# Filter generator products in three half-precision parts instead of one fp32 product

### Which function is being tuned?

```python
def _hyena_filters(length, w1, b1, w2, b2, w3, b3, w4, freq):
    ...
    hdn = jnp.sin(fr * (hdn @ w3.astype(f32) + b3.astype(f32)))     # (length, 64)
    filt = hdn @ w4.astype(f32)                                     # (length, 4 * 1024)
    ...
    return filt.reshape(length, HYENA_ORDER, 2, HYENA_WIDTH) * decay[:, None, None]

def _layer(x, ...):
    hn = _rms_norm(x, pre_g)
    proj = jnp.einsum('bsd,de->bse', hn, w_in)
    q, k, v, gate_a, u_hy, gate_h, merge = jnp.split(proj, _split_points(), axis=-1)
    ...
    filt = _hyena_filters(s, fw1, fb1, fw2, fb2, fw3, fb3, fw4, ffreq)
    zz = hx1.astype(f32) * _long_conv(hv, filt[:, 0, 0], filt[:, 0, 1], skip[0])
    zz = hx2.astype(f32) * _long_conv(zz, filt[:, 1, 0], filt[:, 1, 1], skip[1])
    ...
```

### What was edited?

The product of a filter pair becomes three half-precision products that add up in PSUM: high part times high part, high times low, low times high, on both row halves in turn. `h3` is kept as a high and a low half-precision part in the room of the fp32 tensor: ScalarE rounds the sine, VectorE subtracts. Each unit's block of `filt_w4` is loaded as fp32 into one buffer, ScalarE scales and rounds it (`early_hi`), VectorE makes the low part (`early_lo`), and two buffers hold the pairs of parts. VectorE does `early_lo` in the chunk before the one in which the unit begins, after the taps and ahead of the filter pairs' results. A power of two from the largest weight is the scale, and `gen_scale` takes it off again where the decay is multiplied in. The load of a block waits until the block before it has been split, the decay loads and the first pair wait for `h3`'s low part, and some loads are issued in another order.

```diff
--- before.py
+++ after.py
...
         H3_AT = ARENA - T // 2
-        h3 = part(T // 2, H3_AT)
+        h3 = part(T // 2, H3_AT).bitcast(FP16).rearrange("p (h c) -> p h c", h=2)
...
         f_max, f_all_max = wsc[:, SC:SC + 2], wsc[:, SC + 3:SC + 5]
-        f_scale, f_descale, f_negative, f_masked = (wsc[:, SC + 12 + i:SC + 13 + i] for i in range(4))
+        f_scale, f_descale, f_negative, f_masked, w4_scale, gen_scale = (wsc[:, SC + 12 + i:SC + 13 + i] for i in range(6))
         xt = grid(NT, D)
...
         early_short = [xt_words[:, 40 * FQ:48 * FQ].rearrange("p (n m) -> p n m", n=4), early_hs[1][:, 0:4, :]]
-        early_w4 = [part(2 * FQ) for _ in range(3)]
+        early_w4 = part(2 * FQ)
+        early_w4_16 = [part(2 * FQ).bitcast(FP16).rearrange("p (h c) -> p h c", h=2) for _ in range(2)]
         early_dec = [xt_words[:, 16 * FQ:24 * FQ], part(8 * FQ)]
...
-        LOADS = {7: (("w", 0), ("d", 0), ("w", 1), ("w", 2), ("d", 2), ("d", 1)), 8: (("w", 3),), 9: (("w", 4), ("d", 3), ("d", 4)),
+        def early_splits(c):
+
+            return [u for u in range(len(UNITS)) if SLOT0 - 1 + first_pair(u) // NSP == c]
+
+        LOADS = {6: (("w", 0),), 7: (("d", 0), ("d", 2), ("w", 1), ("d", 1)), 8: (("w", 2), ("w", 3)), 9: (("w", 4), ("d", 3), ("d", 4)),
                  10: (("w", 5), ("d", 5), ("w", 6), ("d", 6)), 11: (("w", 7),), 12: (("w", 8), ("d", 7), ("d", 8), ("w", 9)),
...
                 taps = ins["filt_w4"][0].rearrange("k (o e c) -> k o e c", o=2, e=2)
-                if u >= 3:
-                    sp.wait_ge(S["f_gen"], 2 * first_pair(u - 2))
+                if u >= 1:
+                    sp.wait_ge(S["w4_lo"], u)
                 for h in range(2):
-                    sp.dma_start(early_w4[u % 3][FHID * h:FHID * h + FHID, :].rearrange("p (e c) -> p e c", e=2),
-                                 taps[:, o, :, FQ * half:FQ * half + FQ]).then_inc(ld_w4[u % 3], 16)
+                    sp.dma_start(early_w4[FHID * h:FHID * h + FHID, :].rearrange("p (e c) -> p e c", e=2),
+                                 taps[:, o, :, FQ * half:FQ * half + FQ]).then_inc(ld_w4, 16)
...
                 if b == 7:
-                    sp.wait_ge(S["h_sin"], 3)
+                    sp.wait_ge(S["h_arg"], 4)
                     sp.wait_ge(S["b_stored"], 16)
...
                 pool.wait_ge(sums_out[n], 16 * NSUM // 2)
-            pool.wait_ge(S["h_sin"], 3)
+            pool.wait_ge(S["h_arg"], 4)
             pool.wait_ge(S["n_T"], 24)
...
                 if n == 0:
-                    pe.wait_ge(S["h_sin"], 3)
+                    pe.wait_ge(S["h_arg"], 4)
                 if m == 0:
-                    pe.wait_ge(ld_w4[u % 3], 32 * (u // 3 + 1))
+                    pe.wait_ge(S["w4_lo"], u + 1)
                 if n >= 2:
...
                 c = TOK0[UNITS[u][0]] // 2 + P * m
-                for h in range(2):
-                    r = slice(FHID * h, FHID * h + FHID)
-                    pe.matmul(ps[:, 2 * (n % 2) + h, :], h3[r, c:c + P], early_w4[u % 3][r, :], start=True, stop=True
-                              ).then_inc(S["f_gen"], 1)
+                for x, (a, b) in enumerate(((0, 0), (0, 1), (1, 0))):
+                    for h in range(2):
+                        r = slice(FHID * h, FHID * h + FHID)
+                        mm = pe.matmul(ps[:, 2 * (n % 2) + h, :], h3[r, a, c:c + P], early_w4_16[u % 2][r, b, :], start=(x == 0), stop=(x == 2))
+                        if x == 2:
+                            mm.then_inc(S["f_gen"], 1)
...
             pe.wait_ge(S["u_evac"], U_TILES)
-            pe.wait_ge(S["h_arg"], 3)
+            pe.wait_ge(S["h_arg"], 4)
             pe.wait_ge(S["f_gen_used"], 2 * NPAIR)
...
                 rows_, w = (FHID, T) if l < 2 else (P, T // 2)
-                dst = hid[0:FHID, :] if l < 2 else h3
+                dst = hid[0:FHID, :] if l < 2 else hid[:, 0:T // 2]
                 act.activation(dst, xt[0:rows_, 3:5, :].rearrange("p a c -> p (a c)")[:, 0:w], ACT.Sin).then_inc(S["h_sin"], 1)
+                if l == 2:
+                    act.wait_ge(S["h_sin"], 3)
+                    act.activation(h3[:, 0, :], hid[:, 0:T // 2], ACT.Copy).then_inc(S["h_sin"], 1)
+
+            def early_hi(u):
+
+                act.wait_ge(ld_w4, 32 * (u + 1))
+                if u == 0:
+                    act.wait_ge(S["f_maxed"], 3)
+                if u >= 2:
+                    act.wait_ge(S["f_gen"], 2 * first_pair(u - 1))
+                act.activation(early_w4_16[u % 2][:, 0, :], early_w4, ACT.Copy, scale=w4_scale).then_inc(S["w4_hi"], 1)
...
                     sine((c - 3) // 2)
+                for u_ in early_splits(c):
+                    early_hi(u_)
                 if c == 2:
...
                     op = dve.scalar_tensor_tensor(h.rearrange("p (e c) -> p e c", e=2), src.rearrange("p (e c) -> p e c", e=2),
-                                                  f_scale, d.to_broadcast([P, 2, FQ]), ALU.mult, ALU.mult)
+                                                  gen_scale, d.to_broadcast([P, 2, FQ]), ALU.mult, ALU.mult)
                     if t == 0:
...
                         chain(dve.memset(h[0:1, FQ:2 * FQ], 0.0))
-                        chain(dve.tensor_tensor(h[0:1, 0:FQ], src[0:1, 0:FQ], d[0:1, 0, :], ALU.add))
+                        chain(dve.tensor_scalar(h[0:1, 0:FQ], d[0:1, 0, :], f_scale[0:1, :], None, ALU.mult))
                         settle()
-                        op = dve.tensor_scalar(h[0:1, 0:FQ], h[0:1, 0:FQ], f_scale[0:1, :], None, ALU.mult)
+                        op = dve.scalar_tensor_tensor(h[0:1, 0:FQ], src[0:1, 0:FQ], gen_scale[0:1, :], h[0:1, 0:FQ], ALU.mult, ALU.add)
                     op.then_inc(S["f_gen_used"], 1)
...
                 chain(dve.memset(f_masked[0:1, :], 0.0))
-                settle()
+                power_of_two(dve, chain, settle, gen_scale, f_all_max[:, 0:1], 2.0 ** -14)
+                dve.reciprocal(w4_scale, gen_scale).then_inc(S["f_maxed"], 1)
+                chain(dve.tensor_tensor(gen_scale, gen_scale, f_scale, ALU.mult))
+                settle()
+
+            def early_lo(u):
+
+                if u == 0:
+                    dve.wait_ge(S["h_sin"], 4)
+                    dve.tensor_tensor(h3[:, 1, :], hid[:, 0:T // 2], h3[:, 0, :], ALU.subtract).then_inc(S["h_arg"], 1)
+                    dve.wait_ge(S["f_maxed"], 3)
+                dve.wait_ge(S["w4_hi"], u + 1)
+                dve.scalar_tensor_tensor(early_w4_16[u % 2][:, 1, :], early_w4, w4_scale, early_w4_16[u % 2][:, 0, :], ALU.mult,
+                                         ALU.subtract).then_inc(S["w4_lo"], 1)
...
                     argument((c - 2) // 2)
+                for u_ in early_splits(c):
+                    early_lo(u_)
                 for s in range(NSP):
...
```

More of the change, by code:

```diff
@@ L453, in build @@
             hn_saved u_ready u_evac u_mid u_tap u_conv h_mm h_arg h_sin b_mm b_rows b_stored b_copied a_ready a_evac
-            a_score a_max a_prob a_pT a_ptcopied a_ov a_oevac f_gen f_gen_used f_ge f_up f_pq f_maxed f_alled ld_bound ld_ke ld_ko ld_ftab16
+            a_score a_max a_prob a_pT a_ptcopied a_ov a_oevac f_gen f_gen_used f_ge f_up f_pq f_maxed f_alled ld_bound ld_ke ld_ko ld_ftab16 w4_hi w4_lo
             p_first p_hi p_lo f_r f_im f_y f_post
@@ L460, in build @@
         ot_out = [sem(f"ot_out{i}") for i in range(3)]
-        ld_w4 = [sem(f"ld_w4{i}") for i in range(3)]
+        ld_w4 = sem("ld_w4")
         ld_dec, sums_out, ld_piece, px_out = (
```

### What does the profiler show before the change?

The page is one execution under the profiler, slowest core; times in us unless marked ns, Lnnn a source line. Parts: engine busy times, 40 slices in busy tenths (PEclk is TensorE's granted clock), DMA queues, the critical chain, the costliest instruction groups (busy, mean ns, idle before and its releaser), DMA issues. The chain is left out here.

```text
span 2586.7 us, 36439 instructions
## 1 busy us (share of the span) xinstructions
PE 2506.6 (97%) x14232; PEld 1538.0 (59%) x14232; DVE 1537.4 (59%) x2591; ACT 960.3 (37%) x1919; POOL 479.0 (19%) x462
## 2 busy tenths in 40 slices
PE   7999999899999999999999999999999999999997
PEld 4444343356676767666888888656444444444586
DVE  6756656635564556565169999776774345433543
ACT  5322212235555555555543333232562123211231
POOL 0104544500000001010034453413100000000000
PEclk9999999999999999999989999999999999999999
DMA  5824535333343435353244343535422121111132
GB/s 186 317 96 163 190 140 205 143 136 128 124 168 120 161 143 184 125 186 113 109 190 157 134 176 113 196 139 199 154 72 103 52 82 33 33 33 35 56 99 82
DMA packets 145266, 341.28 MB, mean 132 GB/s; under 512 B 8137, under 2 KB 102581, under 8 KB 138056
## 3 DMA queue, kind: packets, MB, share of 16 engines
q1 hardware_dynamic: 126312, 238.94, 27.0%
q0 software_dynamic: 18640, 93.72, 9.5%
q10 hardware_dynamic: 144, 6.29, 0.8%
HBM read 215.10 MB, written 130.12 MB: 133 GB/s over the span
## 5 line engine op out<-in xcount | busy, mean ns | idle before, releaser
L1300 PE MATMUL ps<-mem 128*128 128x512 f16 (+1 forms) x9312 | 1738.2, 346 | 19.6 <-DVE mem L882 10.1
L1300 PEld LDWEIGHTS ps<-mem 128*128 128x128 f16 x9312 | 924.4, 102 | 802.2 <-issue 65.2
L2187 DVE CUSTOM_DVE_ANT_0 mem<-ps,mem 128x256 f32<-128x256 f32 (+2 forms) x288 | 90.2, 354 | 271.3 <-PE ps L1433 270.4
L857 ACT ACTIVATE mem<-mem 128x2048 f16<-128x2048 f32 (+1 forms) x56 | 108.6, 1939 | 361.3 <-DVE mem L875 361.0
L882 DVE SCALAR_TENSOR_TENSOR mem<-mem 128x2048 f16<-128x2048 f32 (+1 forms) x56 | 132.7, 2370 | 136.4 <-ACT mem L857 136.3
L1782 ACT ACTIVATE mem<-ps 128x512 f32<-128x512 f32 (+1 forms) x144 | 72.3, 502 | 313.6 <-PE ps L1446 313.1
L845 POOL PARTITION_ALL_REDUCE mem<-mem x56 | 47.0, 840 | 740.4 <-DVE mem L838 713.3
L1552 PE MATMUL ps<-mem 128*128 128x256 f32 x768 | 171.4, 380 | 0.7 <-POOL mem L1213 0.2
L1487 PE MATMUL ps<-mem 128*128 128x256 f32 (+1 forms) x640 | 168.7, 422 | 0.0
L1552 PEld LDWEIGHTS ps<-mem 128*128 128x128 f32 x768 | 144.5, 190 | 24.2 <-issue 5.5
L2219 DVE TENSOR_TENSOR mem<-mem 128x1024 f16<-128x1024 f32 x96 | 117.3, 1222 | 51.5 <-ACT mem L1803 51.3
(11 more groups left out here) (191 smaller groups left out, 2489.1 us busy)
## 6 DMA issues: line engine op xcount, KB each, us to landing
s_ks<-mem SPq DMA_DIRECT2D x96, 512.0 KB, 2.7
mem<-s_ks SPq DMA_DIRECT2D x23, 2048.0 KB, 8.9
mem<-in_w_in SPq DMA_DIRECT2D x44, 1024.0 KB, 6.3
s_sums<-mem POOLq DMA_DIRECT2D x24, 1024.0 KB, 4.3
mem<-s_sums SPq DMA_DIRECT2D x48, 512.0 KB, 3.9
s_uc<-mem POOLq DMA_DIRECT2D x24, 768.5 KB, 6.2
mem<-s_uc SPq DMA_DIRECT2D x18, 1024.0 KB, 7.2
s_og<-mem POOLq DMA_DIRECT2D x72, 132.0 KB, 2.2
```

Source lines behind the costliest of these rows:

```text
L857: act.activation(w_place(b)[:, 0, 0:chunks(b)], raw_of(b), ACT.Copy, scale=wscale[b % 3]).then_inc(S["w_hi"], 1)
L1300: mm = pe.matmul(out, lhs(a, k), rhs(b, k), start=(k == 0 and x == 0), stop=(k == kc - 1 and x == 2))
L2187: op = dve.tensor_tensor_reduce(l[:, x, c0:c1], ps[:, 2 + N % 2, 2 * P * x + c0:2 * P * x + c1], bias[:, x], -1.0, -NEG, ALU.add, ALU.min, ...
```

### How fast was the old version?

| | before |
|---|---|
| median of 3 runs | 2592.0 us (2584.46 to 2596.24) |
| span of the profiled execution | 2586.7 us |
| PE busy in it | 2506.6 us, 97% |
| DVE / ACT / POOL busy | 1537.4 / 960.3 / 479.0 us |
| stretch with filter pairs, 177 to 500 us | PE busy about 95%, DVE about 63%, ACT about 22% |
| granted PE clock in the four parts of that stretch | 1.00, 0.98, 1.00, 0.96 |

### Did it help?

Slower: a run takes 0.76% more time than it did.

The changed kernel takes 2611.0 us (median of 4 runs, 2605.97 to 2615.51) against 2591.7 us before, measured beside it. The ratio is 1.0076 (95% interval 1.0054 to 1.0097): 0.8% slower, 19 us. The prediction of 2594 us missed, and the time lies at the very edge of its range, 2577 to 2611 us. The profiled executions differ a little more, 2613.7 us against 2586.7 us. The kernel before was measured again beside each set of experiments: 2592.3 us beside the first four, 2589.1 us beside the last two.

A forecast was written before the change was run, and what follows sets the result against it. PE was taken to bound the stretch with the filter pairs. Faster pairs and vanished load waits (-15 - 6) against waits in second slots, first slots and the first unit (+15 + 5 + 3) gave about +2 us: 2594 us, range 2577 to 2611.

The forecast's parts named there:

- TensorE's gain is given back as waits for VectorE: Stretch with the filter pairs: PE's gain is lost to waits for VectorE's low part, sum about +2 us.
- term of about 1 us for each unit that begins in a first slot: Odd chunks: taps end just before the pair is wanted, so five units wait about 1 us each, 5 us.
- A pair gets 0.31 us shorter, 15 us in all: PE's 48 filter pairs: three half-precision passes with row halves overlapping save 0.31 us each, 15 us.
- The six units in the second slot after an even chunk wait 15 us together: First pairs of six units wait for VectorE's low part behind the taps, 2 to 3 us each, 15 us.
- The first unit costs 3 us more: First unit: it also waits for h3's low part and its decay load starts later, 3 us.
- The old waits for the weight load go, 6.8 us: PE's waits for the filt_w4 load, 6.8 us, may largely go; counted as -6 in the sum.
- The other side: Strongest way to a faster kernel: VectorE unslowed, waits small, 2578 us; chance of faster by over 0.5% 0.17.
- Row halves do not overlap: Filter pairs on PE: without overlap in half precision a pair takes 1.3 us and the kernel about 2617 us.
- waits under 8 us: Condition for the faster outcome: PE's waits total under 8 us with VectorE's times unslowed, kernel 2578 us.
- 11.2 us of waits: PE's stretch with the filter pairs before the change: no gaps between pairs and projection tiles apart from 11.2 us.

### Why was the prediction wrong?

The main cause of the 19 us is the place of the weights' low part in VectorE's order: behind the weight split and the two taps, in the chunk right before the pair that needs it. With the same work on VectorE, but the high part in the low part's place in the products and the first pair of a unit waiting for the high part alone, the kernel took 2590.1 us and not 2611.0; with both parts made ahead of the taps for ten units and nothing left out it took 2588.6 us. The mechanism, that TensorE's gain is given back as waits for VectorE, was in the prediction. It called the outcome nearly unchanged (+2 us). Its term of about 1 us for each unit that begins in a first slot was far too small, since it left out VectorE's slowed operations and the late decay load there, and it had no term for the clock.

- **A pair gets 0.31 us shorter, 15 us in all.** Right. Start to start with the tile behind it a pair went from 1.06 to 0.75 us, 14.6 us for 48. The two row halves still overlap: six records of a pair end in 0.82 us, where 6 x 0.22 us one behind another would be 1.3 us. The Trainium skill's page "TensorEngine Tiling (Array Packing)", section "Key Properties", says that different tiles can load weights and multiply in parallel, and the trace agrees.
- **The six units in the second slot after an even chunk wait 15 us together.** Close in the sum, 18.3 us, and partly by luck. The first three waited 1.97, 1.66 and 1.66 us, as worked out (2 us). The three short units waited 4.25, 4.39 and 4.36 us, for causes that were not counted: before the first of them the weight split ahead of the taps took 3.71 instead of 2.35 us beside GpSimd, and at the other two VectorE stood idle 1.41 and 1.38 us more for the high part, whose block was loaded late. With the loads of all later blocks left out these two waits were 2.80 us each.
- **The units in a first slot wait about 1 us each.** This is the step that failed most. The four after the first unit waited 2.91, 0.81, 6.30 and 10.88 us, which is 20.9 us and not 4. The prediction read the end of the taps from one chunk in which they took 1.82 us each, and allowed for GpSimd's slowing of VectorE in the second slots alone. The 0.81 us belong to such an undisturbed chunk. At the 2.91 us wait the low part took 2.83 instead of 0.75 us, and at the 6.30 us wait the taps took 3.25 and 3.78 us and the low part 2.83 us, with GpSimd adding at the same time. Taken off, these 2.1 and 5.5 us leave about 0.8 us of each wait (an estimate); at the 10.88 us wait one tap and the low part were 4.0 us slow. So 11.6 of the 20.9 us stand beside slowed operations.
- **What slowed VectorE there.** All six low parts that took 2.8 us ran beside an addition of GpSimd, and none of the ten that took 0.75 us did. The Trainium skill's page "SBUF — State Buffer", section "SBUF: two separate sides", says that VectorE with two inputs in SBUF and a GpSimd operation that reads it take a port pair as "an exclusive lock, not a bandwidth split". The trace fits: the low part began at 423.14 during a GpSimd addition of 3.85 us that ended at 425.42, and it ended 0.55 us later; no run here took GpSimd's work away, so that GpSimd is the cause is read from the traces and not tested.
- **The 10.88 us wait.** VectorE had waited 11.29 us for a decay block before, and began its taps late. The kernel before has the same late load, but there the pair waited only for the result of the pair two before it, 2.87 us. After the change it waits for the two taps and the low part on top, of which one tap and the low part were slowed. With three loads issued earlier and the low part left where it was, this wait was 6.55 us and the kernel took 2602.8 us.
- **The first unit costs 3 us more.** Too much: its waits for the two low parts (of h3 and of the weights) and for VectorE's use of an earlier pair behind the first decay load were 2.72 and 1.43 us, against 1.64 (for the weights) and 1.54 us before, so about 1 us.
- **The old waits for the weight load go, 6.8 us.** About right in TensorE's own account: with the first unit counted apart, three waits of the kernel before went, 8.05 us together (one of them for VectorE), and waits for ScalarE fell by 2.0 us.
- **The clock was left out of the sum.** The granted clock from 420 to 500 us was 0.87 after the change and 0.96 before. Over a stretch of 7 us that TensorE spent idle it was 0.51, about the lower of its two levels (1.2 GHz; the upper is 2.4 GHz). Behind eight of the eleven waits for the low part a tile took 6.0 to 7.5 instead of 5.35 us. All tiles and pairs together lost 15.1 us so, against 5.0 before: 10.1 us more. The Trainium skill's page "Perfetto Trace Analysis", section "Matmul Optimizations", says that the matmul engine scales its power with utilization and wants matmuls back to back. The rows fit that by the granted clock, which fell while TensorE idled.
- **The sum of the stage.** Pairs, second slots, first slots, first unit, old waits, waits for ScalarE and slowed products: -14.6 + 18.3 + 20.9 + 1.0 - 8.05 - 2.0 + 10.1 = 25.7 us, of 26.0 us by which the stage grew in the profiled executions.
- **The other side was named wrong.** "Row halves do not overlap" and "waits under 8 us" were the ways out of the range; what came was longer waits and the clock behind them. The time for halves that do not overlap, 2617 us, does not come out of its own terms: 48 pairs of 1.3 instead of 0.75 us would add 26 us to 2594, which is 2620 us. The prediction's 11.2 us of waits before the change are those at the pairs alone; the tiles waited 7 us more.

A rival explanation, that the single fp32 buffer is refilled too late, looked strong since ScalarE waited 48.3 us for it. With all loads of the filter weights but the first left out, the kernel still took 2607.6 us. Late loads are a second cause: two weight blocks and the last decay block issued earlier bring 7 to 8 us with the low part behind the taps (with intervals that overlap), 16 us with it ahead, and 7 us in the kernel before, which has part of that lateness already. How the 16 us divide between the two weight blocks and the decay block was not tried.

### What carries over to other kernels?

When work on the bounding engine is made shorter by handing preparation to another one, ask where in that engine's queue the preparation stands when it is wanted, not whether the engine has time: VectorE was 35% idle here, and TensorE waited up to 10.9 us for an operation of 0.75 us and what stood ahead of it. Put such a step ahead of the long operations of its chunk: that alone turned 2611.0 into 2588.6 us here. Reckon the lateness with the slow times of the operations ahead of it, and add what the engine loses behind each wait.

### What did the runs show that was not expected?

- The clock's share: behind waits of 2 to 11 us the next tile took 0.7 to 2.2 us longer (behind a wait of 1.97 us 7.04 against 5.35 us), so that 30.1 us of added idle time came with 10.1 us of slower products. With the split ahead and the loads early the slower products fell to 1.7 us, less than before the change (5.0 us), and the granted clock from 420 to 500 us was 1.00.
- Two repairs seem to bring more together than apart: 22.4 us for the split ahead, 8.2 us for the early loads, 38.2 us for both (2611.0 to 2572.8 us). The 7.6 us between 30.6 and 38.2 are not much more than the uncertainty of about 5 us that each of these times has, so this is not shown.
- The kernel before had 7 us to gain from three loads alone. The profile showed them as a wait of VectorE for decays and two waits of TensorE for weights, 2.8 and 2.4 us.
